# One core, a hybrid block in float32: the first stage's loads and first two units reordered

**Profile.** One profiled execution on the slowest core, in us unless ns is written; L12 is line 12 of the kernel. 1 busy time (PEld: TensorE's weight loads), 2 busy tenths in 40 slices (PEclk: granted clock), 3 DMA queues, 4 the chain that ended last, 5 costly groups with the idle time before them and its releaser, 6 DMA issues.

```text
span 1208.8 us, 16113 instructions
## 1 busy us (share of the span) xinstructions
PE 1153.3 (95%) x5876; PEld 918.8 (76%) x5876; DVE 737.4 (61%) x948; ACT 463.8 (38%) x812; POOL 527.3 (44%) x376
## 2 busy tenths in 40 slices
PE   5999999999989999999999999999989989999996
PEld 4686778877868777777778888876667768888774
DVE  5796664442356788888883111625764578886963
ACT  4325411215465333232232333434354443343553
POOL 4456520212225455545555444532237367532533
PEclk9999999999999999999999999999999999999998
DMA  8774341205213233233232323422123242122221
GB/s 270 102 88 71 48 57 36 36 1 140 70 35 105 70 105 104 70 103 104 71 103 95 97 96 99 145 71 69 35 70 85 55 123 71 35 71 71 70 70 70
DMA packets 101630, 99.37 MB, mean 82 GB/s; under 512 B 4804, under 2 KB 96069, under 8 KB 101061
## 3 DMA queue, kind: packets, MB, share of 16 engines
q1 hardware_dynamic: 101572, 98.59, 30.4%
HBM read 94.38 MB, written 4.19 MB: 82 GB/s over the span
## 4 chain that ended last, share of the span: by engine, by line
PE 61%; issue 15%; DVE 10%; POOL 9%; ACT 3%; DMA 1%; DVEq 0%; POOLq 0%; SPq 0%; ACTq 0%
PE ps L1799 15%; PE ps L1800 15%; PE ps L1801 15%; POOL w_lo L536 8%; PE ps L2276 4%; PE ps L2006 2%; PE ps L1999 2%; PE ps L2214 1%; PE ps L1968 1%; PE ps L2224 1%; PE ps L1989 1%; DVE conv L1637 1%; DVE v L1233 1%; PE ps L2101 1%; PE ps L1963 1%
## 5 line engine op out<-in xcount | busy, mean ns | idle before, releaser
L536 POOL TENSOR_TENSOR w_lo<-raw,w_hi 128x512 fp32r<-128x512 f32 x332 | 470.0, 1428 | 638.7 <-ACT w_hi L662 638.4
L662 ACT ACTIVATE w_hi<-raw 128x512 fp32r<-128x512 f32 x332 | 197.4, 618 | 231.2 <-PE ps L1801 209.2
L1799 PE MATMUL ps<-x_a,w_hi 128*128 128x512 f32 x624 | 253.1, 406 | 14.5 <-POOL w_lo L536 5.5
L1800 PE MATMUL ps<-x_a,w_hi 128*128 128x512 f32 x624 | 244.8, 392 | 0.0
L1801 PE MATMUL ps<-x_a,w_lo 128*128 128x512 f32 x624 | 244.6, 392 | 0.0
L1799 PE MATMUL ps<-x_b,w_hi 128*128 128x512 f32 x416 | 165.4, 398 | 2.7 <-POOL w_lo L536 1.4
L1801 PE MATMUL ps<-x_b,w_lo 128*128 128x512 f32 x416 | 162.3, 390 | 0.0
L1800 PE MATMUL ps<-x_b,w_hi 128*128 128x512 f32 x416 | 162.0, 389 | 0.0
L1799 PEld LDWEIGHTS ps<-x_a,w_hi 128*128 128x128 f32 x624 | 118.1, 189 | 54.8 <-issue 24.3
L1801 PEld LDWEIGHTS ps<-x_a,w_lo 128*128 128x128 f32 x624 | 118.1, 189 | 25.4
L1800 PEld LDWEIGHTS ps<-x_a,w_hi 128*128 128x128 f32 x624 | 118.3, 190 | 25.0 <-issue 2.2
(11 more groups left out here) (346 smaller groups left out, 1652.4 us busy)
## 6 DMA issues: line engine op xcount, KB each, us to landing
raw<-in_w_up SPq DMA_DIRECT2D x44, 512.0 KB, 4.3
raw<-in_w_in SPq DMA_DIRECT2D x32, 512.0 KB, 8.0
raw<-in_c_w_in SPq DMA_DIRECT2D x24, 512.0 KB, 4.6
raw<-in_a_w_in SPq DMA_DIRECT2D x18, 512.0 KB, 4.4
raw<-in_w_down SPq DMA_DIRECT2D x16, 512.0 KB, 4.3
raw<-in_w_out SPq DMA_DIRECT2D x8, 512.0 KB, 4.4
raw<-in_c_w_out SPq DMA_DIRECT2D x8, 512.0 KB, 4.2
raw<-in_w_down SPq DMA_DIRECT2D x8, 384.0 KB, 3.4
```

Source lines behind the costliest of these rows:

```text
L536: nc.gpsimd.tensor_tensor(ring_half(WL, n), raw_half(n), f32(ring_half(WH, n)), SUB) \
L662: nc.scalar.activation(ring_half(WH, n), raw_half(n), ACT.Copy).then_inc(w_hi, 1)
L1799: mm(out, w_hi_, x_hi_, start=first, stop=False)
L1800: mm(out, w_hi_, x_lo_, start=False, stop=False)
```

**Old kernel.**

| | before |
|---|---|
| median of 3 runs | 1218.21 us (1213.53 to 1221.34) |
| profiled execution, its own time | 1210.9 us |
| profiled execution, span | 1208.8 us |
| granted clock, mean | 0.991 |
| PE busy | 1153.3 us (95%) |
| PE weight loads busy | 918.8 us (76%) |
| DVE busy | 737.4 us (61%) |
| POOL busy | 527.3 us (44%) |
| ACT busy | 463.8 us (38%) |
| DMA, share of 16 engines (q1) | 30.4% |

**Reference program.**

```python
def first_block(x, attn_norm_w, w_in, ...):
    h = x
    for l in range(DEPTH):
        n = _rms_norm(h, attn_norm_w[l])
        proj = jnp.einsum('bsd,dc->bsc', n, w_in[l])
        (gq, gk, gv, gg, ga, gb, rq, rk, rv, rg) = jnp.split(proj, split_idx, axis=-1)
        ...
```

**Modification.** The four loads of x become eight, by halves of 512 columns, the first four ahead of the first weight pair and the other four behind it. The identity and the seventeen parameter loads are issued by ScalarE ahead of its first table load. The norm weights get a semaphore and a transpose of their own, behind the first two x tiles; the other parameters are transposed after the fourth. VectorE takes the scaled copies' low parts between the x tiles. ScalarE splits weight halves 0 and 1 before and after the first square, GpSimd ahead of its sums. TensorE goes through units 0 and 1 block by block (k), with the transposes of x tiles 4 to 7 between the blocks, then through units 2 and 3 as before; the matmul that sums the squares follows.

```diff
@@ -276,6 +276,7 @@
         stat_filled, rstd_ready = sem("stat_filled"), sem("rstd_ready")
         dchain, achain, gchain = sem("dve_step"), sem("act_step"), sem("pool_step")
         x_in, c_in, out_done = sem("x_in"), sem("const_in"), sem("out_done")
+        x_rest_in, vec_in, vec_filled = sem("x_rest_in"), sem("vec_in"), sem("vec_filled")
         c2_in, x2_in, ali_in = sem("const2_in"), sem("x2_in"), sem("alibi_in")
         x_kept, ident_in = sem("x_kept"), sem("ident_in")
         xt_filled = sem("xt_filled")
@@ -363,30 +364,12 @@
                     sp.dma_start(RAW[:, slot, k0:k0 + kn, :], rows(w, r0 + k0 * P, kn, c0)) \
                         .then_inc(raw_in[slot], 16)
 
+            w_in = a["w_in"][0]
             for b in range(NB):
-                sp.dma_start(XTOK[:, b, :], a["x"][0, b * P:(b + 1) * P, :]).then_inc(x_in, 16)
-            sp.dma_start(IDENT[:, :], const["ident"]).then_inc(ident_in, 16)
-            r = 0
...
-            for name, n in VECS:
-                sp.dma_start(ROWS[r:r + n, 0, :], srcs[name].rearrange("(k p) -> k p", p=P)) \
-                    .then_inc(c_in, 16)
-                r += n
-            w_in = a["w_in"][0]
-            sp.dma_start(ROWS[0:48, 1, :], a["gdn_conv_w"][0].rearrange("i (t p) -> (i t) p", p=P)) \
-                .then_inc(c_in, 16)
...
-            sp.dma_start(ROWS[0:124, 4, :], dc[124:248, :]).then_inc(c_in, 16)
+                sp.dma_start(XTOK[:, b, 0:512], a["x"][0, b * P:(b + 1) * P, 0:512]).then_inc(x_in, 16)
             pair(0, 0, w_in, 512)
+            for b in range(NB):
+                sp.dma_start(XTOK[:, b, 512:D], a["x"][0, b * P:(b + 1) * P, 512:D]).then_inc(x_rest_in, 16)
             pair(1, 1, w_in, 768)
             sp.dma_start(ABR[:, :, :], w_in[:, 4 * GW:4 * GW + 8].rearrange("(k p) c -> p k c", p=P)) \
                 .then_inc(c2_in, 16)
@@ -558,12 +541,14 @@
                         nc.gpsimd.tensor_tensor(ACC[:, :], ACC[:, :], squares[:, k % 2, :], ADD) \
                             .then_inc(acc_done, 1)
 
+            split_lo(0)
+            split_lo(1)
             add_squares(0, 0, 2, SC[:, 2:4, :])
-            split_lo(0)
+            split_lo(2)
             add_squares(0, 2, 4, SC[:, 2:4, :])
-            split_lo(1)
+            split_lo(3)
             add_squares(0, 4, POOL_SQUARES, SC[:, 2:4, :])
-            for u in range(1, 14):
+            for u in range(2, 14):
                 unit(u)
 
             gp.wait_ge(gb_ready, 1)
@@ -690,15 +675,37 @@
                 nc.scalar.activation(RSTD[:, :], RSTD[:, :], ACT.Exp, scale=-0.5).then_inc(rstd_ready, 1)
 
 
+            nc.scalar.dma_start(IDENT[:, :], const["ident"]).then_inc(ident_in, 16)
+            r = 0
...
+            for name, n in VECS:
+                nc.scalar.dma_start(ROWS[r:r + n, 0, :], srcs[name].rearrange("(k p) -> k p", p=P)) \
+                    .then_inc(vec_in, 16)
+                r += n
+            nc.scalar.dma_start(ROWS[0:48, 1, :], a["gdn_conv_w"][0].rearrange("i (t p) -> (i t) p", p=P)) \
+                .then_inc(c_in, 16)
...
+            nc.scalar.dma_start(ROWS[0:124, 4, :], dc[124:248, :]).then_inc(c_in, 16)
             table(EXP_SET)
             act.wait_ge(par_ready, 1)
             act.wait_ge(ones_ready, 5)
             for k in range(KT):
                 act.wait_ge(op_src, k + 1)
                 operand_hi(XT[:, k, :], XA[:, k, 0, :], vec("attn_norm_w", k))
+                if k == 0:
+                    split_hi(0)
                 square(0, k, XT[:, k, :], SC[:, 2 + k % 2, :])
-                if k % 2 == 1:
-                    split_hi(k // 2)
+                if k in (0, 2, 4):
+                    split_hi(k // 2 + 1)
             split_hi(4)
             split_hi(5)
 
@@ -1200,26 +1207,36 @@
                 dve.wait_ge(xt_filled, k + 1)
                 v.tensor_copy(XT[:, k, :], PS[:, 4 + k % 4, :]).then_inc(op_src, 1)
 
-            for k in range(4):
+            x_tile(0)
+            x_tile(1)
+            dve.wait_ge(vec_filled, 1)
+            v.tensor_copy(VEC[:, :], PS[:, 3, 0:NVEC]).then_inc(par_ready, 1)
+            dve.wait_ge(par_ready, 1)
+            x_tile(2)
+
+            def low(k):
+                dve.wait_ge(op_src, k + 1)
+                operand_lo(k, XT[:, k, :], XA[:, k, 1, :], XA[:, k, 0, :], vec("attn_norm_w", k))
+
+            low(0)
+            x_tile(3)
+            low(1)
+            low(2)
+            dve.wait_ge(par_filled, 1)
+            v.tensor_copy(GCW[:, :, :].rearrange("p a b -> p (a b)"), PS[:, 3, NVEC:NVEC + 48]) \
+                .then_inc(par_ready, 1)
+            v.tensor_copy(MCW[:, :, :].rearrange("p a b -> p (a b)"), PS[:, 3, NVEC + 48:NVEC + 180]) \
+                .then_inc(par_ready, 1)
+            low(3)
+            v.tensor_copy(DCW[:, :, :].rearrange("p a b -> p (a b)"), PS[:, 2, 0:248]).then_inc(par_ready, 1)
+            for k in range(4, KT):
                 x_tile(k)
-
-            dve.wait_ge(par_filled, 1)
-            v.tensor_copy(VEC[:, :], PS[:, 0, 0:NVEC]).then_inc(par_ready, 1)
-            v.tensor_copy(GCW[:, :, :].rearrange("p a b -> p (a b)"), PS[:, 0, NVEC:NVEC + 48]) \
-                .then_inc(par_ready, 1)
-            v.tensor_copy(MCW[:, :, :].rearrange("p a b -> p (a b)"), PS[:, 0, NVEC + 48:NVEC + 180]) \
-                .then_inc(par_ready, 1)
-            v.tensor_copy(DCW[:, :, :].rearrange("p a b -> p (a b)"), PS[:, 1, 0:248]).then_inc(par_ready, 1)
+                low(k)
+                if k >= POOL_SQUARES:
+                    accumulate(0, k, SC[:, 2 + k % 2, :])
             dve.wait_ge(par_ready, 4)
             fw, p0 = (VEC[:, VEC_AT[n]:VEC_AT[n] + KT] for n in ("final_norm_w", "pre0"))
             v.tensor_tensor(p0, p0, fw, MUL)
-            for k in range(KT):
-                if k < 4:
-                    x_tile(k + 4)
-                dve.wait_ge(op_src, k + 1)
-                operand_lo(k, XT[:, k, :], XA[:, k, 1, :], XA[:, k, 0, :], vec("attn_norm_w", k))
-                if k >= POOL_SQUARES:
-                    accumulate(0, k, SC[:, 2 + k % 2, :])
 
             def conv_tile(u):
 
@@ -1852,7 +1869,10 @@
                             four_halves(m, X, fill, 4)
                         if q == U7:
                             return
-                        if u == q:
+                        if u == U1:
+                            input_quad()
+                            stat(midway)
+                        elif u == q:
                             for j in range(4):
                                 if m >= 4:
                                     pe.wait_ge(bank_free, m + j - 3)
@@ -1932,21 +1952,47 @@
 
             pe.wait_ge(x_in, 16 * NB)
             pe.wait_ge(ident_in, 16)
-            for k in range(4):
-                x_tile(k)
-
-            pe.wait_ge(c_in, 16 * 17)
             pe.wait_ge(ones_ready, 5)
-            c = 0
-            for slot, n, bank in ((0, NVEC, 0), (1, 48, 0), (2, 66, 0), (5, 66, 0), (3, 124, 1), (4, 124, 1)):
+            x_tile(0)
+            x_tile(1)
+            pe.wait_ge(vec_in, 16 * 12)
+            tr(PS[:, 3, 0:NVEC], ROWS[0:NVEC, 0, :], IDENT[0:NVEC, 0:NVEC]).then_inc(vec_filled, 1)
+            x_tile(2)
+            x_tile(3)
+
+            pe.wait_ge(c_in, 16 * 5)
+            pe.wait_ge(par_ready, 1)
+            c = NVEC
+            for slot, n, bank in ((1, 48, 3), (2, 66, 3), (5, 66, 3), (3, 124, 2), (4, 124, 2)):
                 if slot == 3:
                     c = 0
                 ins = tr(PS[:, bank, c:c + n], ROWS[0:n, slot, :], IDENT[0:n, 0:n])
                 c += n
             ins.then_inc(par_filled, 1)
-            for k in range(4, KT):
-                x_tile(k)
-            pe.wait_ge(par_ready, 4)
+
+            def input_quad():
+
+                for j in range(2):
+                    pe.wait_ge(w_hi, j + 1)
+                    pe.wait_ge(w_lo, j + 1)
+                for k in range(4):
+                    operand(k)
+                    for j in range(2):
+                        ins = three(PS[:, j, :], WH[:, j, k, :], WL[:, j, k, :],
+                                    XA[:, k, 0, :], XA[:, k, 1, :], k == 0, False)
+                        if k == 3:
+                            ins.then_inc(half_done, 1)
+                    if k == 1:
+                        pe.wait_ge(x_rest_in, 16 * NB)
+                        x_tile(4)
+                        x_tile(5)
+                    if k == 2:
+                        x_tile(6)
+                    if k == 3:
+                        x_tile(7)
+                pe.wait_ge(par_ready, 4)
+                for j in range(2, 4):
+                    half_unit(j, PS[:, j, :], XA, 0, 4, True, False)
 
             def ret_head(h):
```

(16 more changed lines are left out.)

**Predicted.** It took the start to be bound by TensorE's wait for first operands, through loads, norm weights and splits; 5 us from the scaled copy and about 2 from the splits, 6.5 in all, gave 1218.2 less 6.5, 1211.7 us, range 1205 to 1217.5.

**Outcome.** Run time stayed within half a per cent, up by 0.33%.

The changed kernel takes 1219.94 us (1217.29 to 1224.71) where the kernel before, timed beside it, takes 1215.65 us (1212.59 to 1221.43): a ratio of 1.0033, 95% interval 1.0021 to 1.0045. It is slower by about 4 us. The profiled execution took 1219.24 us, its span is 1216.5 us.

What follows compares the result with a forecast made beforehand.

Steps and rivals of the forecast that it cites:

- TensorE waits for its first operands here: At the kernel's start TensorE is not the limit: idle 4.40 us before its first product at 19.91.
- The first scaled copy at about 9 instead of 14.08 us: Parameter issues off x's queue, half of x awaited, norm weights transposed alone: first scaled copy 5 us earlier.
- its forecast of 27.5 to 28: Start of the statistics product, which was at 34.31 us before, forecast near 27.5 to 28.
- its way to the other side: Small loads share transfer engines, weight pair late, last squares delayed: statistics at 35 or later, time about 1219 us.
- Two weight halves split ahead of the sums, worth 2 us: GpSimd splits both first weight halves before the sums of squares: about 2 us more, first product near 13.
- The quad (the first products of four units), 14 to 15 us with its transposes and its start at the lower clock: From first product: 48 products about 12.5 us, some 3.5 us at lower clock; second 16 transposes add 2 us.
- The statistics product follows the quad: Behind the 48 products and second 16 transposes, the statistics product starts near 27.5 to 28 us.
- The late second weight pair: In the strongest way to the other side, the weight pair behind both halves of x comes late.
- What happens here reaches the end: Nearly all of the 6.5 us reaches the end, since a chain of TensorE and VectorE work follows.

**Why the prediction was wrong.**

The prediction was 6.5 us less, 1211.7 us; the kernel became 4 us slower, 1219.94 us, beyond the upper end of its range. (The base of the prediction, 1218.2 us from three runs, lay 2.6 us above the kernel before as timed beside the change.) The main cause of the loss is the place of the last four x tiles. They now come between the first products, and VectorE copies each only behind its work on the one ahead, 2.2 to 4.0 us from copy to copy, so the statistics product (the matmul that sums the squares) waits for that chain. From the copy of the norm weights to the first convolution tile the changed kernel takes 28.48 us, the kernel before 24.34. With the transposes and copies of these tiles put back ahead of the first product, everything else as changed, it takes 24.37; the tile starts at 37.95 us instead of 43.50 (38.14 before; 1.4 us of this comes from an earlier copy of the norm weights in that execution), and the ratio falls from 1.0033 to 1.0007 (0.9991 to 1.0023). The other 1.2 of the 5.4 us by which the tile comes later is the later copy of the norm weights, 15.02 instead of 13.80 us.

- **TensorE waits for its first operands here: right.** It did before and does so still.
- **The first scaled copy at about 9 instead of 14.08 us: the step that failed first, and the largest.** It came at 15.30, and that is 6.3 of the about 10 us by which the statistics product missed its forecast of 27.5 to 28. The prediction counted the issue time that SyncE no longer spends on the identity and the parameters, and not that ScalarE, which makes the scaled copy, now spends it. ScalarE issues these eighteen loads from 0.74 to 12.02 us (SyncE had taken from 2.60 to 9.27) and then loads its table until 13.33, so it could not start before that. There was also less to win than the prediction read: in the kernel before, the last parameter row held up the parameters' transposes by 0.35 us, since TensorE was busy with x until 12.65. In the changed kernel ScalarE then waits another 1.97 us for the norm weights. The small loads now travel beside x and the first weights: from 5 to 15 us the transfer engines are busy for 0.98 to 1.00 of the time, the last norm weight came in at 14.58 us and the last other parameter at 20.05. The prediction had this sharing as its way to the other side, but not in its sum. With the same loads put back on SyncE's queue, ahead of the weights, they were in by 8.63 and 11.53 and the first scaled copy ran at 9.54; but the weight pair came in by 18.64 and the first product at 22.20, while in the changed kernel the first weight split, at 15.94, waits for no load. In neither kernel were both early. The trace agrees with the Trainium skill, DMA: Bandwidth & Descriptors, section "Issuing engines are not separate DMA queues", which says that transfers of all issuing engines run on the same 16 DMA engines and interleave, and that a second issuing engine saves only issue time.
- **Two weight halves split ahead of the sums, worth 2 us: mis-sized.** From the first scaled copy to the first product it was 5.83 us before (14.08 to 19.91) and 5.57 after (15.30 to 20.87), a gain of 0.3. The two low splits take 3.55 us one behind the other, and both must be done; behind them TensorE also waits for the last parameter and transposes it. In the kernel with the last tiles transposed first, moving that wait behind the first two units brought the first product from 21.17 to 19.70, but the statistics product only from 34.12 to 33.64, because the sums of squares then ended last.
- **The quad (the first products of four units), 14 to 15 us with its transposes and its start at the lower clock: right.** It ran from 20.87 to 35.5.
- **The statistics product follows the quad: wrong.** It waited 2.42 us more, for the last sum of squares. The prediction named late squares of the last tiles as the way to the other side, with the statistics at 35 us or later and a time of about 1219 us, and that is what came; but it left this time outside its range and put the delay down to TensorE's products. It did not follow VectorE's program order, in which copy, low part and sum of a tile stand ahead of the next copy. With all four copies ahead of the sums on VectorE alone, the statistics product came at 34.93 us with no idle time of note, the stretch from the norm weights to the convolution tile fell to 25.40 us, and the ratio was 1.0018 (1.0007 to 1.0030). The late second weight pair that it named as well did not show: no weight split of the first 45 us waits for a load.
- **Missing from the sum: the clock behind that hole.** After the idle 2.42 us, the statistics took 2.01 us instead of 1.02 and the next matmuls 0.63 instead of 0.39, at a granted clock of 0.80 from 35 to 40 us; from the statistics to the first convolution tile it was 5.58 us instead of 3.83. With two extra matmuls in the hole it was 4.17, though the time of that kernel did not fall.
- **What happens here reaches the end: right as far as measured.** The first convolution tile is 5.36 us later, and at 260 us into the span the profiled executions are still 5.2 us apart; the time is 4.3 us longer. In the kernels tried, time and tile rank nearly alike; the kernel before and the one with the next copy moved ahead of the sum stand out of order, within the intervals. The two profiled executions end 7.7 us apart. The other 2.5 us come behind 260 us, where the profile of the kernel with the tiles first falls back as well, from 0.3 us ahead of the kernel before to 3.5 behind; the cause is not shown.

What stays open is the share of the later start in the time. The norm weights were copied between 13.58 and 16.77 us in the six profiled kernels that load them by ScalarE's queue, one execution each, which is as much as the terms in dispute. With the next copy merely moved ahead of each sum, the stretch from the norm weights to the convolution tile fell by 2.6 us to 25.84, yet the ratio stayed at 1.0035; there the norm weights came latest, and no run shows whether that belongs to the kernel or to the one execution. No kernel here issued the small loads from an engine that waits at that time, as GpSimd does in the changed kernel for 15.54 us ahead of its first split.

**What to carry to other kernels.**

When a tile passes through several engines, follow the program order of each engine on paper before moving it: a copy placed behind a sum that waits for another engine makes a pipeline into a single file. Moving small loads to another queue changes when they are issued, which engine spends its time on that, and whom they compete with; price the landing of everything that the first product needs, together. And the value of an earlier start is bounded by what ends next, here the sums of squares, so look for that row before counting the whole gain.

**What the runs showed of the hardware.**

Small loads that share the transfer engines with megabytes land late and unevenly: the wait for the last norm weight ended at 13.14 to 16.33 us over six kernels with the same loads, that for the last other parameter at 19.68 to 22.39 in the five where TensorE waits for it ahead of the first product. Their issue slows too: on ScalarE's queue the instruction for a 4 KB load took about 0.3 us at 2 us into the span and 1.31 us at 4.89, with the loads of x and of the first weights under way; on SyncE's queue ahead of the weights it stayed at 0.3.

TensorE's matmuls were back at the lower clock (0.63 us instead of 0.39) after 2.42 and 2.60 us of idle time in two kernels and kept the higher one after 1.23, 0.98 and 0.69 us in three others. The Trainium skill, TensorE: Matmul & The Clock Gate, Part 1, says that the gate follows how busy the array has been of late; these rows agree.
